# First transfers, first decays and one weight load in another order, in an encoder on eight cores

## The chip, the cores and the metric

The kernel runs on the 8 cores of one Trainium2 chip. Each core takes one sequence of the batch (2048 tokens of 1024 numbers) and all the weights; no core waits for another, but they read the same memory. The time is the device time of the slowest core, in microseconds, and the median of three runs stands for the kernel.

On a core TensorE (PE) multiplies, ScalarE (ACT) and VectorE (DVE) work element by element, SyncE (SP) issues transfers, and GpSimd (POOL) issues here only those transfers that turn float32 in memory into bfloat16 on the chip, which is all the weights.

## The reference

```python
def _gla_mixer(x, w_in, w_gate_up, b_gate, gn, w_out):
    q, k, v, r, gl = split(x @ w_in)
    log_a = log_sigmoid(gl @ w_gate_up + b_gate) / 16
    # per chunk of 64 tokens: cum = cumsum(log_a), tot = its last row
    k_dec = k * exp(tot - cum);  upd = k_dec^T v
    state = exp(tot) * state + upd;  o = q @ state      # one state per head
    return (rmsnorm_per_head(o) * gn * silu(r)) @ w_out

x = x + gla_mixer(rmsnorm(x, a_norm), ...)       # layer 0
x = x + conv_ffn(rmsnorm(x, f_norm[0]), ...)
x = x + short_conv_mixer(rmsnorm(x, b_norm), ...) # layer 1
x = x + conv_ffn(rmsnorm(x, f_norm[1]), ...)
return rmsnorm(x, final_norm)
```

## The kernel before, in words

The residual stream X stays on the chip, as 16 tiles of 128 tokens. The work goes through five stages in one fixed order: gated attention, feed-forward 0, the short convolution, feed-forward 1, the last norm. There is no planner: each engine runs its instructions in the order in which the program text calls them, and a call adds a semaphore wait for whatever its buffers still need. SP and POOL are such orders too: a wait on one of them holds back every transfer that stands behind it.

**The start** (`gla_start`, `gla_first`). SP loads tile 0 of X, the constants, the norm's weights (gamma) and tiles 1 to 3. It then waits until the query weights Wq have landed, loads tiles 4 to 7 and the small vectors, waits for the key weights Wk, and goes on with the output weights. POOL loads the small gate-down weights Wg, then Wq, then the gate-up weights (WGU), waits for tile 5 of X, and loads Wr, Wk and Wv.

A tile is normalized in steps (`norm_tile`): ACT squares and sums it (L331) and makes the reciprocal root (L333, L335), DVE multiplies (L351), PE transposes it in eight pieces (`turn_pe`, L373), and ACT (even tiles, L294) or DVE (odd tiles, L295) copies the result to XN. Four tiles make a segment. For segment 0 follow the gate-down projection (`g_gate`: PE L729, ACT L742), the log-sigmoids of a tile (`g_softplus`: PE L765, ACT L767 and L769), its decays (`g_decay`: PE L777 and L784, ACT L788 and L789) and the queries (`g_q`: PE L729 with wq, 8 matmuls for each of 4 heads, ACT L748). After that come tiles 4 to 7 in the same way, the queries of segment 1, the output gate (Wr, 128 matmuls) and the scan, whose first key step has DVE at L797.

**The convolution** (`sconv`). The norms before it are made while feed-forward 0 ends, a tile at a time; each tile is transposed by a DMA of SP (L142), not by PE. The weights lie in a ring of 16 slots on POOL's queue. They come in four groups of three loads (input, gate and hidden part, 0.5 MB each), six slots a group from the start of either half. A group serves 8 units of 24 matmuls (L555): for two column blocks, each of the four quarters of the tokens. Quarter 4 needs tiles 12 to 15. The second group's loads wait for nothing but its slots, which the last matmuls of feed-forward 0 leave free.

Of the kernel before, what the change touches and what calls it, by code (L numbers as in the profile page):

```python
# [34 lines left out]
NTT = T // 128  # L35
# [155 lines left out]
class Prog:  # L191
# [333 lines left out]
    def sconv(self, next_tile):  # L525
        nc = self.nc
        Y, bY = [], []
        for hh, off in ((0, A_HA), (1, A_HB)):
            t, bufs = self.at("sc_y", off, [128, KC, 1024], BF16, KC * 2)
            Y.append(t)  # L530
            bY.append(bufs)
        Cs, bC, A, bA, Bs, bB, Zb, bZ = [], [], [], [], [], [], [], []
        for i in range(2):
            for (ts, bs, off, n) in ((Cs, bC, 0, 512), (A, bA, 4096, 512), (Bs, bB, 8192, 512), (Zb, bZ, 12288, 514)):
                t, (bf,) = self.at("sc_s", A_S1 + off + i * (2048 if n == 512 else 2080), [128, n], F32)
                ts.append(t)
                bs.append(bf)
        win = self.b_w_in.rearrange("(kc p) c -> p kc c", p=128)
        wout = self.b_w_out.rearrange("(j p) c -> j p c", p=128)
        cw = lambda tap, j: self.vcol("b_conv%d" % tap, j)  # L540
        NB = 2
        for j0 in range(0, KC, NB):
            self.ring.align()
            ws = [self.ring.load(win[:, :, sg * D + j0 * 128: sg * D + (j0 + NB) * 128], 128, [KC, NB * 128])
                  for sg in range(3)]
            for jb in range(NB):
                j = j0 + jb
                for tt in range(4):
                    s = tt % 2
                    pb = [self.bank() for _ in range(3)]  # L550

                    def mm(w, bank):
                        ins = None
                        for kc in range(KC):
                            ins = nc.tensor.matmul(self.PS[:, bank, :], w.ap[:, kc, jb * 128:(jb + 1) * 128],  # L555
                                                   self.xn(kc, tt * 4), start=(kc == 0), stop=(kc == KC - 1))
                        return ins
                    for sg in range(3):
                        self.pe.op(self.bXN[tt * 4:tt * 4 + 4] + ws[sg].buf, [self.bPS[pb[sg]]],
                                   lambda: mm(ws[sg], pb[sg]))  # L560
                    self.act.op([self.bPS[pb[1]]], [bC[s]], lambda: nc.scalar.copy(Cs[s][:], self.PS[:, pb[1], :]))
                    self.act.op([self.bPS[pb[0]]], [bB[s]], lambda: nc.scalar.copy(Bs[s][:], self.PS[:, pb[0], :]))
                    if tt == 0:
                        self.dve.op([], [bZ[s]], lambda: nc.vector.memset(Zb[s][:, 0:2], 0.0))
                    else:
                        self.act.op([bZ[1 - s]], [bZ[s]], lambda: nc.scalar.copy(
                            Zb[s][:, 0:2], Zb[1 - s][:, 512:514]))
                    self.dve.op([bC[s], self.bPS[pb[2]]], [bZ[s]], lambda: nc.vector.tensor_tensor(
                        Zb[s][:, 2:514], Cs[s][:], self.PS[:, pb[2], :], ALU.mult))
                    self.act.op([bZ[s]], [bA[s]], lambda: nc.scalar.activation(  # L570
                        A[s][:], Zb[s][:, 2:514], AF.Copy, scale=cw(2, j)))
                    self.dve.op([bZ[s], bA[s]], [bA[s]], lambda: nc.vector.scalar_tensor_tensor(
                        A[s][:], Zb[s][:, 1:513], cw(1, j), A[s][:], ALU.mult, ALU.add))
                    self.dve.op([bZ[s], bA[s]], [bA[s]], lambda: nc.vector.scalar_tensor_tensor(
                        A[s][:], Zb[s][:, 0:512], cw(0, j), A[s][:], ALU.mult, ALU.add))
                    self.dve.op([bA[s], bB[s]], [bY[tt // 2][j * 2 + tt % 2]], lambda: nc.vector.tensor_tensor(
                        Y[tt // 2][:, j, tt % 2 * 512:(tt % 2 + 1) * 512], A[s][:], Bs[s][:], ALU.mult))
        self.ring.align()
        wo = [self.ring.load(wout[kc], 128, [D]) for kc in range(KC)]
        for i in range(NTT):  # L580
            self.proj_tile(Y[i // 8], [bY[i // 8][k * 2 + i // 4 % 2] for k in range(KC)], wo, KC, i, i % 8)
            if i >= 1:
                next_tile(i - 1)
        next_tile(NTT - 1)

    def gla_start(self):

        nc = self.nc
        xv = self.x.rearrange("(i p) d -> i p d", p=128)
        win = self.a_w_in.rearrange("(kc p) c -> p kc c", p=128)  # L590
# [2 lines left out]
        self.dve.op([], [self.bones], lambda: nc.vector.memset(self.cst[:, 1:2], 1.0))  # L593
        self.sp.dma(self.X[:, 0, :], xv[0], [], self.bX[0])
        self.sp.dma(self.consts[:], self.consts_d, [], [self.bconst])
        self.load_gamma("a_norm")
        for i in range(1, 4):
            self.sp.dma(self.X[:, i, :], xv[i], [], self.bX[i])

        XNB, bXNB = self.at("xnb", A_XNB, [128, KC, 1024], BF16, 8)  # L600
# [29 lines left out]
        self.bSRs = [self.bSR, bsr, self.bSR, self.bSR]  # L630

        self.pool.dma(self.Wg[:], win[:, :, 3072:3088], [], [self.bWg])
        self.pool.dma(self.Wq[:], win[:, :, 0:512], [], self.bWq)
        self.dve.op([], [self.bWGU], lambda: nc.vector.memset(self.WGU[:], 0.0))
        self.pool.dma(self.WGU[0:17, :], self.a_wgu, [], [self.bWGU])
        self.dve.op([], [self.bGL], lambda: nc.vector.memset(self.GL[:], 0.0))
        self.dve.op([], [self.bGL], lambda: nc.vector.memset(self.GL[0:17, :], 1.0))
        self.dve.op([], [self.bones], lambda: nc.vector.memset(self.onesV[:], 1.0 / DV))
        self.dve.op([self.bconst], [self.bones], lambda: nc.vector.tensor_copy(self.identb[:], self.ident))
        self.sp.wait(self.bWq[0].w)  # L640
        for i in range(4, 8):
            self.sp.dma(self.X[:, i, :], xv[i], [], self.bX[i])
        self.sp.dma(self.vecs[:], self.vecs_d, [], [self.bvecs])
# [45 lines left out]
    def gla_first(self):  # L689

        st = [self.norm_tile("a_norm", i, True) for i in range(3)]
        self.turn_pe(st[0])
        st.append(self.norm_tile("a_norm", 3, True))
        for i in range(1, 4):
            self.turn_pe(st[i])
        self.g_gate(0)
        self.g_softplus(0)
        self.g_q(0, 0)
        self.g_q(0, 1)
        self.g_softplus(1)  # L700
        self.g_decay(0)
        self.g_q(0, 2)
        self.g_q(0, 3)
        st = [self.norm_tile("a_norm", i, True) for i in range(4, 7)]
        self.g_decay(1)
        self.turn_pe(st[0])
        st.append(self.norm_tile("a_norm", 7, True))
        for i in range(1, 4):
            self.turn_pe(st[i])
        for j in range(HEADS):  # L710
            self.g_q(1, j)
        for jh in range(2):
            for sg in range(2):
                for j in range(4 * jh, 4 * jh + 4):
                    self.g_r(sg, j)
        self.dve.op([], self.bS, lambda: self.nc.vector.memset(self.S[:], 0.0))
        self.late_wo()
        self.singles = (0, 1, 2, 3)
# [355 lines left out]
```

How the kernel before makes its waits and increments, by code:

```python
    def wait(self, tok):  # L78
        if tok is None:
            return
        if self.seen.get(tok.sem, 0) >= tok.val:
            return
        self.eng.wait_ge(tok.sem, tok.val)
        self.seen[tok.sem] = tok.val
# [12 lines left out]
    def done(self, ins, reads, writes):  # L97
        self.n += 1
        ins.then_inc(self.sem, 1)
        tok = Tok(self.sem, self.n)
        for b in reads:
            b.r[self.sem] = tok
        for b in writes:
            b.w = tok
            b.r = {}
        return tok
# [13 lines left out]
    def wait(self, tok):  # L120
        if tok is None:
            return
        if self.seen.get(tok.sem, 0) >= tok.val:
            return
        self.eng.wait_ge(tok.sem, tok.val)
        self.seen[tok.sem] = tok.val
# [1 line left out]
    def dma(self, out, in_, reads, writes, extra_waits=(), transpose=False):  # L128
        for t in extra_waits:
            self.wait(t)
        for b in reads:
            self.wait(b.w)
        for b in writes:
            self.wait(b.w)
            for t in b.r.values():
                self.wait(t)
        k = self.i % len(self.sems)
        self.i += 1
        self.cnt[k] += 16
        sem = self.sems[k]
        if transpose:
            self.eng.dma_start_transpose(out=out, in_=in_).then_inc(sem, 16)
        else:
            self.eng.dma_start(out=out, in_=in_).then_inc(sem, 16)
        tok = Tok(sem, self.cnt[k])
        for b in reads:
            b.r[sem] = tok
        for b in writes:
            b.w = tok
            b.r = {}
        return tok
```

## Time and profile before

| what | us |
|---|---|
| median of the three runs | 1510.04 (1509.15 to 1588.21) |
| the profiled execution | 1510.03 |
| its span, first to last instruction, slowest core | 1508.7 |
| spans of the eight cores | 1499.3 to 1508.7 |
| PE busy on the slowest core | 1446.9 (96%) |

Lines such as L729 are those of the kernel before. "Idle ... <- X" after a row says how long the engine stood still ahead of it and what ended that. Times within the execution count from the first instruction of that core.

### The profile page before, as it was taken

The numbers are of one execution on the slowest core, as the hardware profiler recorded it, in microseconds if no ns is written. First come the engines' busy times: TensorE is split into PE (matmuls) and PEld (weight loads), VectorE is DVE, ScalarE is ACT, GpSimd is POOL, SyncE is SP. The second block draws the span as 40 slices with busy tenths as digits, with TensorE's granted clock in tenths as the row PEclk, the third lists the DMA queues.
The fourth block names the chain that finished last, engine by engine and source line by source line (L and its number), as shares of the span: only waits on it lengthen the run. The fifth ranks groups of instructions, "written<-read, shape, count | busy, mean of one in ns | idle before, by whom it ended". The sixth has DMA issues, their size and how long they took to land.

```text
span 1508.7 us, 19954 instructions; the slowest of 8 cores (1499.3 to 1508.7 us)
## 1 busy us (share of the span) xinstructions
PE 1446.9 (96%) x6960; PEld 659.1 (44%) x6960; DVE 808.8 (54%) x992; ACT 649.0 (43%) x1071; POOL 68.3 (5%) x102
## 2 busy tenths in 40 slices
PE   4799999987999999999999899999999999999998
PEld 2344444433444444444444344444444444444443
DVE  2336714765555445545567455566555345545567
ACT  4456656765442044204455333344543034304454
POOL 1000000000100000000000000100010000000000
PEclk9899999998999999999999999999999999999999
DMA  8931110171613033302347323355333022202214
GB/s 180 202 127 22 22 43 13 30 91 42 92 29 56 0 43 50 52 10 38 49 71 97 51 35 42 57 92 90 57 57 56 1 43 50 41 16 43 49 42 182
DMA packets 120338, 89.12 MB, mean 59 GB/s; under 512 B 62495, under 2 KB 107824, under 8 KB 120240
## 3 DMA queue, kind: packets, MB, share of 16 engines
q0 software_dynamic: 54336, 49.34, 22.8%
q1 hardware_dynamic: 65904, 38.50, 10.4%
q8 instruction: 58, 0.95, 0.3%
q14 instruction: 40, 0.33, 0.1%
HBM read 114.09 MB, written 8.39 MB: 81 GB/s over the span
## 4 chain that ended last, share of the span: by engine, by line
PE 90%; ACT 3%; DVE 3%; DMA 2%; issue 2%; SPq 0%; ACTq 0%; DVEq 0%
PE PS L478 39%; PE PS L406 27%; PE PS L729 11%; PE PS L555 10%; ACT xtm L331 1%; DMA xnb_u<-xtm 1%; DMA X<-x 1%; DVE gl_s_u L827 1%; PE PS L777 1%; PE PS L819 1%; DVE PS L875 1%; PE PS L784 1%; PE PS L848 0%; PE PS L765 0%; DVE xtm L351 0%
## 5 line engine op out<-in xcount | busy, mean ns | idle before, releaser
L406 PE MATMUL PS<-wring_u,ffn_h_u 128*128 128x512 bf16 x1408 | 304.9, 379 | 0.0
L478 PE MATMUL PS<-xna_u,wring_u 128*128 128x512 bf16 x1344 | 293.8, 380 | 2.6 <-DVE ffn_h_u L511 2.6
L478 PE MATMUL PS<-xnb_u,wring_u 128*128 128x512 bf16 x1344 | 292.0, 379 | 0.0
L413 DVE TENSOR_TENSOR X<-X,PS 128x512 f32<-128x512 f32 x256 | 173.9, 686 | 158.0 <-PE PS L406 157.9
L497 ACT ACTIVATE ffn_a_u<-PS,vecs_sb 128x1024 f32<-128x1024 f32 x88 | 98.0, 1114 | 277.5 <-PE PS L478 277.5
L406 PEld LDWEIGHTS PS<-wring_u,ffn_h_u 128*128 128x128 bf16 x1408 | 137.8, 98 | 166.1
L478 PEld LDWEIGHTS PS<-xna_u,wring_u 128*128 128x128 bf16 x1344 | 131.8, 98 | 162.6 <-issue 5.2
L478 PEld LDWEIGHTS PS<-xnb_u,wring_u 128*128 128x128 bf16 x1344 | 131.5, 98 | 158.6
L510 ACT ACTIVATE ffn_a_u<-ffn_a_u 128x1024 f32<-128x1024 f32 x88 | 93.0, 1057 | 229.6 <-DVE ffn_a_u L506 229.6
L511 DVE TENSOR_TENSOR ffn_h_u<-ffn_a_u,PS 128x1024 bf16<-128x1024 f32 x88 | 107.5, 1222 | 125.3 <-ACT ffn_a_u L510 116.5
L504 DVE SCALAR_TENSOR_TENSOR ffn_a_u<-ffn_g_u,vecs_sb,ffn_a_u 128x1024 f32<-128x1024 f32 x88 | 113.0, 1285 | 79.5 <-ACT ffn_g_u L503 74.3
L506 DVE SCALAR_TENSOR_TENSOR ffn_a_u<-ffn_g_u,vecs_sb,ffn_a_u 128x1024 f32<-128x1024 f32 x88 | 113.0, 1284 | 9.2
L331 ACT ACTIVATE xtm<-X 128x1024 bf16<-128x1024 f32 x80 | 84.4, 1055 | 69.2 <-DVE X L413 60.0
L351 DVE SCALAR_TENSOR_TENSOR xtm<-X,rst,gamma 128x1024 bf16<-128x1024 f32 x64 | 81.6, 1281 | 35.4 <-ACT rst L335 32.6
L555 PE MATMUL PS<-xnb_u,wring_u 128*128 128x512 bf16 x384 | 86.0, 384 | 4.1 <-DMA xnb_u<-xtm 4.1
L498 ACT COPY ffn_g_u<-PS 128x1024 f32<-128x1024 f32 x88 | 88.5, 1005 | 0.0
L555 PE MATMUL PS<-xna_u,wring_u 128*128 128x512 bf16 x384 | 84.2, 379 | 0.0
L406 PE MATMUL PS<-wo_u,gl_of_u 128*128 128x512 bf16 x256 | 61.5, 396 | 4.7 <-DVE gl_of_u L876 4.7
L729 PE MATMUL PS<-wv_u,xnb_u 128*128 128x512 bf16 x256 | 60.4, 380 | 0.0
L555 PEld LDWEIGHTS PS<-xnb_u,wring_u 128*128 128x128 bf16 x384 | 37.9, 99 | 50.9 <-issue 6.7
L827 DVE SCALAR_TENSOR_TENSOR gl_s_u<-gl_s_u,dec,PS 128x256 f32<-128x256 f32 x128 | 52.8, 476 | 9.7 <-PE PS L819 9.7
L555 PEld LDWEIGHTS PS<-xna_u,wring_u 128*128 128x128 bf16 x384 | 37.5, 98 | 45.3
(97 smaller groups left out, 1047.1 us busy)
## 6 DMA issues: line engine op xcount, KB each, us to landing
wring_u<-f_w_up POOLq DMA_DIRECT2D x14, 1024.0 KB, 11.7
wring_u<-f_w_down POOLq DMA_DIRECT2D x44, 256.0 KB, 7.3
X<-x SPq DMA_DIRECT2D x16, 512.0 KB, 9.4
out<-X SPq DMA_DIRECT2D x16, 512.0 KB, 2.6
wring_u<-f_w_up POOLq DMA_DIRECT2D x8, 768.0 KB, 10.3
wring_u<-b_w_in POOLq DMA_DIRECT2D x12, 512.0 KB, 8.0
X<-a_w_out SPq DMA_DIRECT2D x8, 512.0 KB, 14.9
gamma<-gam SPq DMA_DIRECT2D x5, 512.0 KB, 8.6
```

The source lines that it names most:

```text
L331: self.act.op(self.bX[i], [self.bXTM[s], self.bSS[s]], lambda: nc.scalar.activation(self.XTM[s][:], self.X[:, i, :], AF.Square, accum_out= ...
L406: ins = nc.tensor.matmul(self.PS[:, b, :], Y[:, k, yi * 128:(yi + 1) * 128], w[k].ap[:, n * 512:(n + 1) * 512], start=(k == 0), stop=(k == ...
L413: lambda: nc.vector.tensor_tensor(xs, xs, self.PS[:, b, :], ALU.add))
L478: ins = nc.tensor.matmul(self.PS[:, bank, :], blk.ap[:, kc, q * 128:(q + 1) * 128], self.xn(kc, hh * 8 + t * 4), start=(kc == 0), stop=(kc ...
L497: self.act.op(bg, [bA[s]], lambda: nc.scalar.activation(a[:], psg, AF.Copy, scale=cw(2, j)))
L498: self.act.op(bg, [bG[s]], lambda: nc.scalar.copy(gb[:, 2:2 + 1024], psg))
L504: self.dve.op([bG[s], bA[s]], [bA[s]], lambda: nc.vector.scalar_tensor_tensor(a[:], gb[:, 1:1025], cw(1, j), a[:], ALU.mult, ALU.add))
L506: self.dve.op([bG[s], bA[s]], [bA[s]], lambda: nc.vector.scalar_tensor_tensor(a[:], gb[:, 0:1024], cw(0, j), a[:], ALU.mult, ALU.add))
L510: self.act.op([bA[s]], [bA[s]], lambda: nc.scalar.activation(a[:], a[:], AF.Silu))
L511: self.dve.op([bA[s]] + bu, [bH[hh][jj + jb]], lambda: nc.vector.tensor_tensor(H[hh][:, jj + jb, :], a[:], psu, ALU.mult))
L555: ins = nc.tensor.matmul(self.PS[:, bank, :], w.ap[:, kc, jb * 128:(jb + 1) * 128], self.xn(kc, tt * 4), start=(kc == 0), stop=(kc == KC - 1))
L729: ins = nc.tensor.matmul(out(ps), w(kc), rhs_tile(kc), start=(kc == 0), stop=(kc == KC - 1))
```

## The change

Four things move, and nothing is computed otherwise.

1. SP loads tile 1 of X ahead of gamma. POOL loads the gate-up weights ahead of Wq, and issues Wq only when tile 1 has landed. SP's wait ahead of tiles 4 to 7 is for tile 2 and no longer for Wq.
2. Both softplus steps and both decays of tiles 0 and 1 come ahead of the queries of segment 0.
3. The norms, transposes and copies of tiles 4 to 7 stand one by one between those queries, not all behind them.
4. In the convolution POOL waits, ahead of the second group of weights, until the transpose of tile 15 has landed.

```diff
@@ sconv
         for j0 in range(0, KC, NB):
             self.ring.align()
+            if j0 == NB:
+                self.pool.wait(self.bXN[NTT - 1].w)
             ws = [self.ring.load(win[:, :, sg * D + j0 * 128: sg * D + (j0 + NB) * 128], 128, [KC, NB * 128])
                   for sg in range(3)]
@@ gla_start
         self.sp.dma(self.consts[:], self.consts_d, [], [self.bconst])
+        self.sp.dma(self.X[:, 1, :], xv[1], [], self.bX[1])
         self.load_gamma("a_norm")
-        for i in range(1, 4):
+        for i in range(2, 4):
             self.sp.dma(self.X[:, i, :], xv[i], [], self.bX[i])
...
-        self.pool.dma(self.Wq[:], win[:, :, 0:512], [], self.bWq)
         self.dve.op([], [self.bWGU], lambda: nc.vector.memset(self.WGU[:], 0.0))
         self.pool.dma(self.WGU[0:17, :], self.a_wgu, [], [self.bWGU])
+        self.pool.wait(self.bX[1][0].w)
+        self.pool.dma(self.Wq[:], win[:, :, 0:512], [], self.bWq)
...
-        self.sp.wait(self.bWq[0].w)
+        self.sp.wait(self.bX[2][0].w)
         for i in range(4, 8):
@@ gla_first
         self.g_softplus(0)
-        self.g_q(0, 0)
-        self.g_q(0, 1)
         self.g_softplus(1)
         self.g_decay(0)
+        st = [self.norm_tile("a_norm", 4, True)]
+        self.g_decay(1)
+        self.g_q(0, 0)
+        self.turn_pe(st[0])
+        st.append(self.norm_tile("a_norm", 5, True))
+        self.g_q(0, 1)
+        self.turn_pe(st[1])
+        st.append(self.norm_tile("a_norm", 6, True))
         self.g_q(0, 2)
+        st.append(self.norm_tile("a_norm", 7, True))
         self.g_q(0, 3)
-        st = [self.norm_tile("a_norm", i, True) for i in range(4, 7)]
-        self.g_decay(1)
-        self.turn_pe(st[0])
-        st.append(self.norm_tile("a_norm", 7, True))
-        for i in range(1, 4):
-            self.turn_pe(st[i])
+        self.turn_pe(st[2])
+        self.turn_pe(st[3])
```

PE, from the gate-down projection to the queries of segment 1, before and then with the change (where L729, L765, L777 and L784 have become L737, L773, L785 and L792):

```order
L729 MATMUL PS<-xnb_u_52,gl_wg_u_61 16x512 x8
L765 MATMUL PS<-gl_wgu_u_60,gl_gl_u_59 128x512
L729 MATMUL PS<-xnb_u_52,wq_u_53 128x512 x16
L765 MATMUL PS<-gl_wgu_u_60,gl_gl_u_59 128x512
L777 MATMUL PS<-gl_sp_u_58,consts_sb 128x512
L784 MATMUL PS<-consts_sb,gl_sp_u_58 128x2 x4
L729 MATMUL PS<-xnb_u_52,wq_u_53 128x512 x16
L777 MATMUL PS<-gl_sp_u_58,consts_sb 128x512
L784 MATMUL PS<-consts_sb,gl_sp_u_58 128x2 x4
L373 MATMUL PS<-identb,xtm 128x128 x32
L729 MATMUL PS<-xnb_u_52,wq_u_53 128x512 x32
```

```order
L737 MATMUL PS<-xnb_u_52,gl_wg_u_61 16x512 x8
L773 MATMUL PS<-gl_wgu_u_60,gl_gl_u_59 128x512 x2
L785 MATMUL PS<-gl_sp_u_58,consts_sb 128x512
L792 MATMUL PS<-consts_sb,gl_sp_u_58 128x2 x4
L785 MATMUL PS<-gl_sp_u_58,consts_sb 128x512
L792 MATMUL PS<-consts_sb,gl_sp_u_58 128x2 x4
L737 MATMUL PS<-xnb_u_52,wq_u_53 128x512 x8
L373 MATMUL PS<-identb,xtm 128x128 x8
L737 MATMUL PS<-xnb_u_52,wq_u_53 128x512 x8
L373 MATMUL PS<-identb,xtm 128x128 x8
L737 MATMUL PS<-xnb_u_52,wq_u_53 128x512 x16
L373 MATMUL PS<-identb,xtm 128x128 x16
```

The 32 query matmuls of segment 0 no longer stand between the decays, and the transposes of tiles 4 and 5 stand between the queries; those of tiles 6 and 7 still come last.

ACT with the change, the same stretch from the gate's copy on (L767, L769, L788, L789 and L748 have become L775, L777, L796, L797 and L756):

```order
L777 ACTIVATE gl_sp_u_58<-gl_sp_u_58,cst 128x512
L796 ACTIVATE gl_sp_u_58<-PS 128x512
L797 ACTIVATE dec<-PS 128x4x2
L331 ACTIVATE xtm,ss<-X 128x1024
L333 ACTIVATE rst<-ss,cst 128x1
L335 ACTIVATE rst<-rst 128x1
L796 ACTIVATE gl_sp_u_58<-PS 128x512
L797 ACTIVATE dec<-PS 128x4x2
L756 ACTIVATE gl_qt_u_65<-PS 128x512
L294 COPY xnb_u_52<-PS 128x8x128
```

The norm of tile 4 stands between the two decays, ahead of all query evictions; before, all four evictions stood ahead of it.

POOL at the start of the program, as a difference:

```order
 L144 DMA gl_wg_u_61<-a_w_in 128x8x16
+L144 DMA gl_wgu_u_60<-a_wgu 17x512
 L144 DMA wq_u_53<-a_w_in 128x8x512
-L144 DMA gl_wgu_u_60<-a_wgu 17x512
 L144 DMA wr_u_56<-a_w_in 128x8x512 x2
```

Only the gate-up weights change their place; the two new waits of POOL stand ahead of Wq here and ahead of the fourth load of b_w_in later.

## Rows read from the trace of the kernel before

**Rows 1.** Page, part 1, slowest core: busy time, share and instructions.
```profile
PE 1446.9 (96%) x6960; PEld 659.1 (44%) x6960; DVE 808.8 (54%) x992; ACT 649.0 (43%) x1071; POOL 68.3 (5%) x102
```

**Rows 2.** Spans and granted clock of three cores.
```profile
core 1: 1508.7 us, clock 0.989
...
core 3: 1499.3 us, clock 0.990
core 4: 1506.2 us, clock 0.989
```

**Rows 3.** Timeline, core 1, 0 to 52 us: start, length, engine, line, operation.
```profile
5.78 1.28 ACT L331 ACT_TABLE_LOAD   x1 [5.78 <-DMA X<-x]
...
14.65 1.06 ACT L331 ACTIVATE xtm<-X 128x1024 bf16<-128x1024 f32 x1 [0.71 <-DMA X<-x]
...
22.70 3.57 PE L729 MATMUL PS<-xnb_u,gl_wg_u 128*16 128x512 bf16 x8 [1.05 <-DVE xnb_u L295]
...
27.70 5.02 PE L729 MATMUL PS<-xnb_u,wq_u 128*128 128x512 bf16 x16
...
32.96 1.13 PE L777 MATMUL PS<-gl_sp_u,consts_sb 128*128 128x512 f32 x2
...
38.94 1.05 ACT L331 ACTIVATE xtm<-X 128x1024 bf16<-128x1024 f32 x1
...
42.29 0.61 PE L373 MATMUL PS<-identb,xtm 128*128 128x128 bf16 x8 [2.30 <-DVE xtm L351]
...
51.13 8.69 PE L729 MATMUL PS<-xnb_u,wq_u 128*128 128x512 bf16 x32 [0.94 <-DVE xnb_u L295]
```

**Rows 4.** Timeline, core 3: the same two projections.
```profile
20.13 3.23 PE L729 MATMUL PS<-xnb_u,gl_wg_u 128*16 128x512 bf16 x8 [1.05 <-DVE xnb_u L295]
...
46.63 8.81 PE L729 MATMUL PS<-xnb_u,wq_u 128*128 128x512 bf16 x32 [0.94 <-DVE xnb_u L295]
```

**Rows 5.** Groups, core 1, 22.6 to 51.1 us: busy, mean ns, idle before.
```profile
L351 DVE SCALAR_TENSOR_TENSOR xtm<-X,rst,gamma 128x1024 bf16<-128x1024 f32 x4 | 5.1, 1284 | 21.3 <-ACT rst L335 21.3
...
L769 ACT ACTIVATE gl_sp_u<-gl_sp_u,cst 128x512 f32<-128x512 f32 x2 | 1.4, 722 | 0.2
```

**Rows 6.** Timeline, core 1, start of the convolution.
```profile
818.91 10.52 PE L555 MATMUL PS<-xna_u,wring_u 128*128 128x512 bf16 x48
...
819.67 2.62 POOL L144 DMA_DIRECT2D wring_u<-b_w_in  x3 [46.64 <-PE PS L406]
...
838.66 7.03 PE L555 MATMUL PS<-xnb_u,wring_u 128*128 128x512 bf16 x24 [4.05 <-DMA xnb_u<-xtm]
```

**Rows 7.** Timeline, core 3, the same unit as the last of rows 6.
```profile
830.98 5.34 PE L555 MATMUL PS<-xnb_u,wring_u 128*128 128x512 bf16 x24 [1.36 <-DMA xnb_u<-xtm]
```

**Rows 8.** Timeline, core 4: queries of segment 1, and that unit.
```profile
48.23 8.85 PE L729 MATMUL PS<-xnb_u,wq_u 128*128 128x512 bf16 x32 [0.94 <-DVE xnb_u L295]
...
835.38 7.78 PE L555 MATMUL PS<-xnb_u,wring_u 128*128 128x512 bf16 x24 [4.23 <-DMA xnb_u<-xtm]
```

**Rows 9.** Issues, core 1, 803 to 819 us: count, median us to landing.
```profile
xnb_u<-xtm SPq DMA_TRANSPOSE x6, 3.1
```

**Rows 10.** Issues, core 1, 818 to 840 us: KB each, median us to landing.
```profile
wring_u<-b_w_in POOLq DMA_DIRECT2D x3, 512.0 KB, 13.0
...
xnb_u<-xtm SPq DMA_TRANSPOSE x3, 13.1
```

**Rows 11.** Issues, core 1 (tile 1 of X, then first 100 us): KB each, median us to landing.
```profile
X<-x SPq DMA_DIRECT2D x1, 512.0 KB, 9.6
...
wv_u<-a_w_in POOLq DMA_DIRECT2D x2, 1024.0 KB, 41.5
...
wq_u<-a_w_in POOLq DMA_DIRECT2D x1, 1024.0 KB, 18.9
```

**Rows 12.** Windows, core 1: length, busy PE, PEld, DVE, ACT, POOL; clock, DMA share, GB/s.
```profile
20.00:22.50 2.50, 1.01 (x8) 0.77 (x8) 1.79 (x3) 0.13 (x1) 0.00 (x0) 1.00 0.18 27
```

**Rows 13.** Timeline, core 1: first key step of the scan.
```profile
89.28 0.69 DVE L797 TENSOR_TENSOR gl_kd_u<-PS,gl_sp_u 128x512 bf16<-128x512 f32 x1 [6.75 <-PE PS L729]
```

## The prediction, made before the changed kernel ran

> **What bounds the kernel now.** I read busy times first: PE works 1446.9 of 1508.7 us on the slowest core [rows 1]. So only what lets PE stand still, or run at the lower of its two clock levels, can be won, and there are some 60 us of it. The timeline then shows two places that the change touches: the first 51 us, and the start of the convolution.
>
> To see how a microsecond won there reaches the end, I set the cores beside each other. Call Q the start of segment 1's queries, and S what is lost at the convolution's fourth quarter: the idle time, and what its 24 matmuls take beyond the 5.34 us of core 3 [rows 7]. Core 1: Q 51.13 [rows 3], S = 4.05 + 7.03 - 5.34 = 5.74 [rows 6]. Core 3: Q 46.63 [rows 4], S 1.36 [rows 7]. Core 4: Q 48.23, S = 4.23 + 7.78 - 5.34 = 6.67 [rows 8]. Span less Q and S [rows 2] is 1451.8, 1451.3 and 1451.3. The rest of the program takes the same 1451.5 us on every core, and a core's span is **1451.5 + Q + S**. The slowest core is simply that with the largest Q + S, and what is won in either is won in full.
>
> **The convolution's weights behind the last transpose.** Six transposes issued alone took 3.1 us each [rows 9]. The three issued beside the second group of weights (POOL issues it at 819.67 [rows 6]) took 13.1 [rows 10], and PE waited 4.05 us for the last. That wait also lowered the clock: 7.03 us for 24 matmuls is 293 ns each, against 219 in the 48 before it (10.52 us). With the change the queue is empty when tile 15's transpose is issued. Its data are ready about 4.3 us after 818.91 (the last addition 1 us, a norm on ACT 1.8, DVE 1.3, and hand-overs), at 823.2, so it lands at about 826.4. PE wants it 24 x 3 matmuls, 15.7 us, after 818.91, at 834.6. S becomes 0 on every core: **-5.7 us** on core 1, -6.7 on core 4, -1.4 on core 3. The added wait delays the second group from 819.7 to about 826.5. Behind it on POOL stand only later weights, which wait for the first group's slots, 8 x 5.18 = 41 us later, anyway. At 13.0 us a load with its three side by side [rows 10] it lands near 840, and is first used after 8 x 5.18 us, at 860. So the wait costs nothing, and 20 us of cover are left.
>
> **First transfers.** The gate projection starts 8.05 us after the norm of tile 2 (14.65 to 22.70 [rows 3]): ACT's chain of tile 2, a copy, tile 3, its transpose and copy. Tile 2 was what came late: tile 0 was there at 5.78, tile 1 at 2.45 + 9.6 = 12.05 [rows 11], tile 2 at 14.65, three loads of 0.5 MB (gamma among them) in 8.9 us, 3.0 each, with Wq beside them from 2.6 on. Now Wq stays out until tile 1 has landed, for one of these three loads and part of the next. ACT itself cannot be ready for tile 2 before 5.78 + 1.28 + two norms of 1.77 (1.06 for the square [rows 3] and 0.7 for its small steps), 10.6 us. So the gate starts at 18.7 at the earliest and at 22.70 if nothing is won. No row decides between them; I take the middle, 20.8, for the slowest core: **-1.9 us**. Gamma behind tile 1 costs at most 1 to 2 us on tile 0's DVE step, and tile 0 has the time of tile 2's arrival to hide in.
>
> The wait for tile 2 in place of Wq closes a hole: from 20 to 22.5 us the DMA engines were 0.18 busy [rows 12], because tiles 4 to 7 were issued only after Wq. They now come before 25 us, and all that queues behind them (Wr, Wk, the output weights, Wv) some 2 to 3 us earlier. That matters since PE gets ahead too: the first key step needed the DVE folds of the output weights done, and DVE had 6.75 us to spare [rows 13]. With PE 4 us and the loads 2 to 3 us earlier, some 5 are left; no cost.
>
> **Decays first, norms between.** From gate to Q it took 28.43 us on core 1 and 26.50 on core 3 [rows 3, 4]. The difference is the clock: core 1 needed 5.02 us for 16 query matmuls, 8 of them at the lower level (1.2 GHz, 427 ns), the later ones at 216. Now I lay the new order on the same durations, counted from the gate's start. Gate and its copy to 4.2; softplus 0 and 1 on PE from 4.5; ACT exponentials and logarithms (0.60, and 0.72 [rows 5]) to 6.6 and 7.9. Decay 0 on PE 6.8 to 8.7, its two evictions to 9.4; norm 4 on ACT to 11.2, decay 1's evictions to 11.9. PE has decay 1 to 10.5, queries 0 to 12.2. DVE does tile 4 to 12.6 (1.28 [rows 5]), PE turns it, ACT copies to 14.4, norm 5 to 16.2, DVE to 17.5. Transpose 5 (0.61 [rows 3]) to 18.4 holds up queries 2 to 20.1; eviction to 20.7; norm 7 to 22.5; DVE 23.9, transpose 24.7, copy and hand-over: **Q is 25.8 us after the gate** at the full clock. The old order laid out in the same way gives 26.4, so the method is good to some tenths. Moving the norms forward wins so little because each norm now waits behind a query eviction, which waits for PE, which waits for the transpose before it.
>
> What the clock does decides the rest. The trace of before has no decay at the lower level. Bounds: unchanged (1.13 us for L777 [rows 3]) or doubled, which with decay 1 adds up to 1.5 us. Queries 0 at the lower level add 1.7. I take 1.0 of these 3.2, since core 1 came slow out of the gate and core 3 did not [rows 3, 4], and the chip is as slow as its slowest core: 26.8 us, which is -1.6 on core 1.
>
> The last piece is the clock at Q. The 32 query matmuls take 8.69 us [rows 3] where 32 x 0.216 are 6.9: the 11 us ahead of them hold only four transposes and end at the lower level. In the new order PE stands still for at most 2.7 us (queries 1 to transpose 5) before Q. That gives 0 to 1.8 back; I take 0.6.
>
> On the clock there is a rule that speaks against this order. The Trainium skill (TensorE: Matmul & The Clock Gate, HAM oscillation) says that the lower clock is the resting state and that PE waiting between short bursts falls back to it. By it, thin bursts of softplus and decay without queries between them would stay slow, which is the first rival below.
>
> **The sum.** Q = 20.8 + 26.8 = 47.6, S = 0, less 0.6: 1451.5 + 47.0 = 1498.5 us of span. The profiled execution was 1.3 us longer than its span (1510.03 to 1508.7) and equal to the median of 1510.04. So **1499.8 us**, 10.2 us less. Chance 0.64, its own range 1495.5 to 1502.5 (gate at 19.4 to 21.7, stage 25.8 to 28, clock at Q).
>
> **Rivals.**
> 1. *The start wins nothing, the convolution all* (0.17). The stage runs at the lower clock throughout: decays +1.5, four queries +1.7 each, transposes +0.4 each, of which about 6 us lie on the chain: Q = 20.8 + 31.8 = 52.6 at worst, 50 to 51 if more than half is slow. 1451.5 + 50.5 + 1.3 = **1503.3**, 1502.5 to 1505.5. For it: core 1 entered its queries at the lower level. Against it: between decay 0 and transpose 5 PE is nearly always busy.
> 2. *The convolution's stall stays* (0.07): something else slows the last transposes. 47 + 5.7 + 1451.5 + 1.3 = **1505.5**. Against it speaks how sharply 3.1 us turns into 13.1 with the weights.
> 3. *Slower than before: Wq comes last* (0.04). Wq is now issued at about 9 us, behind tile 1, and meets six more loads of SP. It is needed 10.5 us after the gate, at 31; before it took 18.9 us with four loads beside it [rows 11], and would land at 28, or 32 with the two more. But Wv, behind a full queue, took 41.5. If Wq took that, it lands at 50.5, Q is 50.5 + 15.3 = 65.8 and the time **1519**. It is slower than before from a landing at 41.6 on (Q + S was 56.9). For it: tiles 4 to 7 no longer wait for Wq. Against it: they are 2 MB, and done by 22.
> 4. *More than forecast* (0.08): tile 2 so early that ACT bounds, gate at 18.8, stage 25.8, full clock at Q: 1451.5 + 44.6 - 1.8 + 1.3 = **1495.6**, with 1493 as its end.
>
> **The numbers.** The time is the forecast's 1499.8. The range 1494.5 to 1505.5 leaves out the end of rival 4, half of 2 and all of 3, with the forecast's own errors about 0.15. A measurement of this kernel tells about 2% (30 us) from no change; none of the cases comes near that, as S and Q together hold only 57 us: faster 0.01, same 0.98, slower 0.01.
>
> **What would show it.** In the changed trace: no idle time at the fourth quarter, its 24 matmuls in 5.34 us, and transposes at 3.1 us to the last; the second group issued near 826 and no wait for it. Gate at 20 to 21.5 us, Q 26 to 27.5 later, tiles 4 to 7 landed before 25 us. Span less Q again near 1451.5 on each core. The forecast is wrong if PE waits for Wq, if gamma holds up tile 0 by more than 2 us, or if the queries run at 427 ns throughout.

## The result, and the profile after

| | before | after |
|---|---|---|
| median, us | 1510.04 | 1506.46 |
| ratio, 95% interval | | 0.9974 [0.9966, 0.9982] |
| profiled execution, its span | 1510.03, 1508.7 | 1504.55, 1503.2 |
| spans of the eight cores | 1499.3 to 1508.7 | 1496.9 to 1503.2 |
| mean start of the gate projection, G | 21.7 | 21.0 |
| mean of Q - G | 27.2 | 30.3 |
| mean Q | 48.9 | 51.3 |

The change saves 3.6 us of the 10.2 forecast, and the time lies above the range of 1494.5 to 1505.5. The last three rows are means over the eight cores, each read from its timeline. A few executions of either kernel ran at a lower clock and took up to 1789.32 us; the ratios leave them out. The convolution gave what it should. The start lost 2.4 us in Q.

The page of the changed kernel, part 1, slowest core (answers to [rows 1]):

```profile
PE 1450.8 (97%) x6960; PEld 661.0 (44%) x6960; DVE 808.6 (54%) x992; ACT 648.5 (43%) x1071; POOL 68.3 (5%) x102
```

PE is busy 3.9 us longer than in [rows 1], with the same 6960 instructions. The two pages show different cores, but core 5 itself had 1445.0 us before, 5.8 less. Nothing was added, so the same instructions took longer. That is the first sign of the lower clock level.

Spans and granted clock of three cores (answers to [rows 2]):

```profile
core 1: 1500.8 us, clock 0.989
...
core 5: 1503.2 us, clock 0.991
...
core 7: 1496.9 us, clock 0.996
```

Timeline of the changed kernel, slowest core 5, 19 to 60 us: start, length, engine, line, operation, idle time ahead (answers to [rows 3]):

```profile
19.61 3.57 PE L737 MATMUL PS<-xnb_u,gl_wg_u 128*16 128x512 bf16 x8 [1.05 <-DVE xnb_u L295]
...
24.10 1.00 PE L773 MATMUL PS<-gl_wgu_u,gl_gl_u 32*128 32x512 bf16 x2 [0.92 <-ACT gl_gl_u L750]
...
26.44 2.05 PE L785 MATMUL PS<-gl_sp_u,consts_sb 128*128 128x512 f32 x2 [1.33 <-ACT gl_sp_u L777]
...
28.27 1.71 PE L792 MATMUL PS<-consts_sb,gl_sp_u 128*128 128x2 f32 x8
29.84 2.05 PE L785 MATMUL PS<-gl_sp_u,consts_sb 128*128 128x512 f32 x2
...
31.69 1.71 PE L792 MATMUL PS<-consts_sb,gl_sp_u 128*128 128x2 f32 x8
...
33.26 3.57 PE L737 MATMUL PS<-xnb_u,wq_u 128*128 128x512 bf16 x8
...
36.62 1.06 PE L373 MATMUL PS<-identb,xtm 128*128 128x128 bf16 x8
...
37.48 2.58 PE L737 MATMUL PS<-xnb_u,wq_u 128*128 128x512 bf16 x8
...
42.05 0.84 PE L373 MATMUL PS<-identb,xtm 128*128 128x128 bf16 x8 [2.00 <-DVE xtm L351]
...
42.69 5.10 PE L737 MATMUL PS<-xnb_u,wq_u 128*128 128x512 bf16 x16
...
51.67 8.54 PE L737 MATMUL PS<-xnb_u,wq_u 128*128 128x512 bf16 x31 [0.94 <-DVE xnb_u L295]
```

Read the lengths, not only the gaps. A decay's two L785 matmuls take 2.05 us where before they took 1.13 [rows 3]. The eight queries at 33.26 take 3.57 us, 427 ns each, which is the 1.2 GHz level; at 216 ns they would take 1.9. The transpose at 36.62 takes 1.06, against 0.61. PE has no idle time from 26.44 to 39 us, yet the level rises only within the queries at 37.48. On core 1 the window view shows the granted clock for the same work (columns as in [rows 12]):

```profile
23.00:26.00 3.00, 0.75 (x3) 0.12 (x2) 0.00 (x0) 1.94 (x4) 2.91 (x4) 1.00 0.96 266
26.00:36.00 10.00, 9.79 (x28) 5.83 (x29) 1.28 (x1) 4.03 (x10) 1.47 (x2) 0.50 1.10 159
```

In the second window half the clock is granted, while PE is 98% busy. The first window shows that core 1 had been at the full level before, with PE mostly waiting, and lost it at 26 us. Its two softplus matmuls, between the gate and the decays, show the same; core 5 took 1.00 us for them:

```profile
24.08 0.59 PE L773 MATMUL PS<-gl_wgu_u,gl_gl_u 32*128 32x512 bf16 x2 [0.92 <-ACT gl_gl_u L750]
...
26.21 2.04 PE L785 MATMUL PS<-gl_sp_u,consts_sb 128*128 128x512 f32 x2 [1.54 <-ACT gl_sp_u L777]
```

Cores 1, 4 and 6 are like this: up at the end of the gate, down at the first decay. On the other five the level had not been up at all. So there are two ways into the slow decays, and all eight cores took one of them.

On core 5 the window from 26 to 36 us says 1.00 although its matmuls have the lengths of core 1. In the first 40 us the granted clock can thus be missing from the record, and the duration of a known instruction is the safer sign.

The convolution of the changed kernel, core 5 (answers to [rows 6, 8]):

```profile
819.33 10.52 PE L558 MATMUL PS<-xna_u,wring_u 128*128 128x512 bf16 x48
...
827.69 2.62 POOL L144 DMA_DIRECT2D wring_u<-b_w_in  x3 [54.23 <-DMA xnb_u<-xtm]
...
829.69 10.52 PE L558 MATMUL PS<-xnb_u,wring_u 128*128 128x512 bf16 x48
```

And the issues of its stretch from 815 to 842 us (answers to [rows 10]):

```profile
wring_u<-b_w_in POOLq DMA_DIRECT2D x3, 512.0 KB, 13.4
...
xnb_u<-xtm SPq DMA_TRANSPOSE x4, 3.1
```

The fourth quarter now runs within the 48 matmuls from 829.69, with no wait and at 219 ns each. The last four transposes take 3.1 us, and the weights come 8 us later than before without anyone waiting for them.

### The profile page after: what moved, and what is told of

Its sections match the earlier page's. It is cut to its first block, busy times and chain, and to the rows that moved or that the text cites. A ratio compares the mean times of both kernels' runs of the same rounds, so it can differ in the third digit from the quotient of the medians.

```text
span 1503.2 us, 19957 instructions; the slowest of 8 cores (1496.9 to 1503.2 us)
## 1 busy us (share of the span) xinstructions
PE 1450.8 (97%) x6960; PEld 661.0 (44%) x6960; DVE 808.6 (54%) x992; ACT 648.5 (43%) x1071; POOL 68.3 (5%) x102
## 3 DMA queue, kind: packets, MB, share of 16 engines
q0 software_dynamic: 54336, 49.34, 25.8%
## 4 chain that ended last, share of the span: by engine, by line
PE 91%; ACT 3%; DVE 3%; issue 2%; DMA 1%; ACTq 0%; DVEq 0%; SPq 0%
PE PS L478 39%; PE PS L406 27%; PE PS L558 11%; PE PS L737 11%; ACT xtm L331 1%; PE PS L785 1%; DVE gl_s_u L835 1%; PE PS L792 1%; PE PS L827 1%; DVE PS L883 1%; DVE xtm L351 0%; PE PS L773 0%; PE PS L856 0%; DMA X<-x 0%; PE PS L373 0%
## 5 line engine op out<-in xcount | busy, mean ns | idle before, releaser
L478 PEld LDWEIGHTS PS<-xnb_u,wring_u 128*128 128x128 bf16 x1344 | 131.6, 98 | 158.5
L737 PE MATMUL PS<-wv_u,xnb_u 128*128 128x512 bf16 x256 | 62.3, 389 | 0.0
L835 DVE SCALAR_TENSOR_TENSOR gl_s_u<-gl_s_u,dec,PS 128x256 f32<-128x256 f32 x128 | 52.9, 476 | 10.5 <-PE PS L827 10.5
L805 DVE TENSOR_TENSOR gl_kd_u<-PS,gl_sp_u 128x512 bf16<-128x512 f32 x16 | 11.1, 692 | 86.8 <-PE PS L737 77.9
```

What stands on the lines that cost most here:

```text
L478: ins = nc.tensor.matmul(self.PS[:, bank, :], blk.ap[:, kc, q * 128:(q + 1) * 128], self.xn(kc, hh * 8 + t * 4), start=(kc == 0), stop=(kc ...
L737: ins = nc.tensor.matmul(out(ps), w(kc), rhs_tile(kc), start=(kc == 0), stop=(kc == KC - 1))
```

## The experiments

All times are medians; the ratio is to the kernel before on the same chip, which measured 1510.0 to 1510.2. The theory after the result: the convolution's wait is the whole gain, and the new compute order brings the decays to the lower clock. The rival: the transfers, with Wq issued late, are at fault. The texts written ahead of each run call the eight kernels below e1 to e8, in the order in which they stand here.

### The convolution's wait alone, and the start alone

```diff
 # first: before, plus
+            if j0 == NB:
+                self.pool.wait(self.bXN[NTT - 1].w)
 # second: the change, less these two lines
```

> The kernel before, with only the new wait ahead of the convolution's second weights. Theory (the stall was real and is cured, and the new start gives some of it back through the low clock): S is 0 on all cores, Q stays as before (up to 51 to 52 us), so 1451.5 + 51.2 + 1.3 = 1503 to 1505 us, ratio 0.9955 to 0.997, a little faster than the full change (1506.5). Rival (the start is neutral or a gain, and the convolution's wait gives less than its 4 to 6 us): 1507 to 1509, slower than the full change.

> The full change without the convolution's wait. Theory: S is back (4 to 6.7 us on some cores) and Q is 51 to 53 on the slowest core, so 1509 to 1512 us, ratio 1.000 to 1.0015: no gain at all. Rival: 1506 to 1508, the start carries the gain that was measured.

Measured: the convolution alone **1504.84 us, 0.9966 [0.9953, 0.9980]**; the start alone **1511.69 us, 1.0008 [0.9999, 1.0018]**. Both as the theory said. With the wait alone no core stands still at the fourth quarter. Without it every core does (1.1 to 3.2 us), and on five of them the 24 matmuls slow down afterwards, as on core 3 of the second kernel:

```profile
838.18 8.30 PE L555 MATMUL PS<-xnb_u,wring_u 128*128 128x512 bf16 x24 [3.18 <-DMA xnb_u<-xtm]
```

That is 3.18 + 8.30 - 5.34 = 6.1 us lost. The two parts are separable, and the start brings nothing.

### The start taken apart: new transfers, new order

```diff
 # first: the change, but gla_first as before
 # second: the change, but gla_start as before
```

> The new transfers at the start and the convolution's wait, with the old order of decays, queries and norms. Theory: the gate starts 1 to 1.5 us earlier on the slow cores, the stage from gate to Q takes 26.5 to 28.5 as before, Q is 48 to 50: 1501 to 1503 us, the best of the four. Rival (the later Wq or the earlier tiles 4 to 7 hurt): queries wait for Wq, 1505 or more.

> The old transfers, with the new order of decays, queries and norms and the convolution's wait. Theory: the decays run at the lower clock (2.05 and 1.71 us instead of 1.1 and 0.95), the stage takes 29.5 to 32, Q is 51 to 54: 1505 to 1508 us, slower than e1 by 2 or 3. Rival (the order itself wins 1 to 3 us and the transfers lose them): 1500 to 1502.

Measured: new transfers with the old order **1507.60 us, 0.9985 [0.9976, 0.9995]**, so the rival was right and the theory wrong. New order with the old transfers **1505.98 us, 0.9976 [0.9966, 0.9986]**, within the theory's range. Against 1504.84 for neither, the transfers cost 2.8 us and the order 1.1. The first interval meets that of the convolution alone only at its edge, the second shares half of it, so only the transfers' loss is fairly certain. The two do not add up either: together, in the change, they cost 1.6 (1506.46). The timeline of the first, core 7:

```profile
22.41 3.48 PE L734 MATMUL PS<-xnb_u,gl_wg_u 128*16 128x512 bf16 x8 [1.05 <-DVE xnb_u L295]
...
30.01 6.51 PE L734 MATMUL PS<-xnb_u,wq_u 128*128 128x512 bf16 x16 [2.83 <-DMA wq_u<-a_w_in]
...
36.77 1.13 PE L782 MATMUL PS<-gl_sp_u,consts_sb 128*128 128x512 f32 x2
```

The queries wait for Wq (0.6 to 2.8 us on every core), and then most of the 16 run at the low level here (6.51 us, 407 ns each). POOL issued Wq at 8.9 to 10.9 us, behind tile 1, instead of 2.6, and it took 17.0 to 20.1 us, as long as before. In the change no core waits for Wq: the decays stand first and take so long. The decay behind the queries is quick, 1.13. The second, core 1, has the opposite picture:

```profile
29.36 2.05 PE L783 MATMUL PS<-gl_sp_u,consts_sb 128*128 128x512 f32 x2 [1.54 <-ACT gl_sp_u L775]
31.20 1.71 PE L790 MATMUL PS<-consts_sb,gl_sp_u 128*128 128x2 f32 x8
32.76 2.06 PE L783 MATMUL PS<-gl_sp_u,consts_sb 128*128 128x512 f32 x2
```

So the slow decays come from the order, whatever the transfers do. On six cores both decays are slow from their start, on cores 3 and 7 from within the first (core 7 is shown in the last section).

### The clock itself: filler ahead of the decays

The changed kernel, with 104 matmuls of 128 columns of no use, into an unused bank, ahead of, between and behind the transposes of tiles 0 to 3 and around the gate and the softplus.

```diff
+        self.warm(36)
         self.turn_pe(st[0])
+        self.warm(14)
...
         self.g_gate(0)
+        self.warm(7)
         self.g_softplus(0)
         self.g_softplus(1)
+        self.warm(11)
```

> The full change with small matmuls added that nobody reads (identity by identity, 128 columns): 36 ahead of the first transpose, 14 after each of the first three, 8 after the fourth, 7 after the gate projection, 11 after the softplus matmuls. They do no work of the reference. Theory (what the new order lost is the lower clock): the decays run at the full clock (L785 near 1.0 to 1.1 us, L792 0.95), gate to Q takes 25.8 to 27 us instead of 30.3, Q is 46.5 to 49: 1499 to 1503 us, 3 to 5 below the full change. Rival (the chain of waits costs it whatever the clock): stage 29 or more, 1506 or more, since the filler only adds work.

Measured: **1499.39 us, 0.9931 [0.9918, 0.9944]**, 7 us less than the change. More work on PE made the kernel faster. Not all of it is won at the start. The slowest cores of the two profiled executions (0 here, 5 there) differ by 5.1 us: Q is 49.41 instead of 51.67, 2.3 us less, and the rest of the program took 1448.7 us instead of 1451.5, another 2.8 (last section). Core 5 of it:

```profile
19.63 1.89 PE L754 MATMUL PS<-xnb_u,gl_wg_u 128*16 128x512 bf16 x8 [0.60 <-DVE xnb_u L295]
...
24.57 1.10 PE L802 MATMUL PS<-gl_sp_u,consts_sb 128*128 128x512 f32 x2 [0.83 <-ACT gl_sp_u L794]
25.50 0.95 PE L809 MATMUL PS<-consts_sb,gl_sp_u 128*128 128x2 f32 x8
26.32 1.10 PE L802 MATMUL PS<-gl_sp_u,consts_sb 128*128 128x512 f32 x2
...
45.05 8.75 PE L754 MATMUL PS<-xnb_u,wq_u 128*128 128x512 bf16 x32 [0.94 <-DVE xnb_u L295]
```

The gate starts at the same 19.6 us as in the change and lasts 1.89 instead of 3.57; Q comes 25.42 us after it, not 32.06, and at 45.05. The prediction had laid out 25.8 for the full clock, but with the slow gate in it; with a quick one that is 24.1, and cores 2 and 6, where no query ahead of Q is slow either, took 23.96 and 23.83. Core 5 has slow queries on its way (5.11 us for 16 instead of 3.62). Five cores have quick decays like this one (Q - G 23.8 to 25.4), except that on some Q's own queries are quicker. On cores 0, 1 and 3 the level fell again as the decays began, and Q - G was 28.07 on each. Core 0, timeline:

```profile
26.28 1.94 PE L802 MATMUL PS<-gl_sp_u,consts_sb 128*128 128x512 f32 x2 [0.83 <-ACT gl_sp_u L794]
28.01 1.71 PE L809 MATMUL PS<-consts_sb,gl_sp_u 128*128 128x2 f32 x8
29.58 2.05 PE L802 MATMUL PS<-gl_sp_u,consts_sb 128*128 128x512 f32 x2
```

One kernel thus holds both cases: slow decays and 8 slow queries behind them cost 4.1 to 4.2 us of Q - G against cores 2 and 6. The theory holds on five cores, and on three the filler did not keep the level up.

### The decays between the queries, without filler

```diff
         self.g_softplus(1)
-        self.g_decay(0)
         st = [self.norm_tile("a_norm", 4, True)]
-        self.g_decay(1)
         self.g_q(0, 0)
-        self.turn_pe(st[0])
         st.append(self.norm_tile("a_norm", 5, True))
         self.g_q(0, 1)
-        self.turn_pe(st[1])
+        self.turn_pe(st[0])
         st.append(self.norm_tile("a_norm", 6, True))
-        self.g_q(0, 2)
+        self.g_decay(0)
+        self.turn_pe(st[1])
         st.append(self.norm_tile("a_norm", 7, True))
-        self.g_q(0, 3)
+        self.g_q(0, 2)
         self.turn_pe(st[2])
+        self.g_decay(1)
+        self.g_q(0, 3)
         self.turn_pe(st[3])
```

> The full change with a third order: both softplus steps, then queries, norms, transposes and decays alternating, a decay never ahead of the first two query projections. Theory (PE has to be kept busy while ACT works, and norms belong behind work that PE already has): the stage takes 22.6 us at the full clock by the same laying-out, 25 to 27 with part of it at the lower clock; Q is 46 to 48.5, but Wq is needed 6 us after the gate and lands at 27 to 29, some 1 us late: 1499 to 1502 us. Rival (the late Wq or tiles 4 and 5 hold ACT and PE): 1504 to 1507.

Measured: **1497.43 us, 0.9916 [0.9902, 0.9930]**, better than the theory's range. Its slowest core, 6:

```profile
22.45 3.57 PE L737 MATMUL PS<-xnb_u,gl_wg_u 128*16 128x512 bf16 x8 [1.05 <-DVE xnb_u L295]
...
28.67 5.01 PE L737 MATMUL PS<-xnb_u,wq_u 128*128 128x512 bf16 x16 [0.72 <-DMA wq_u<-a_w_in]
33.87 0.61 PE L373 MATMUL PS<-identb,xtm 128*128 128x128 bf16 x8 [0.20 <-DVE xtm L351]
34.31 1.08 PE L785 MATMUL PS<-gl_sp_u,consts_sb 128*128 128x512 f32 x2
...
44.75 7.07 PE L737 MATMUL PS<-xnb_u,wq_u 128*128 128x512 bf16 x32 [0.94 <-DVE xnb_u L295]
```

Eight of the 16 first queries pay for the low level (5.01 us, as in [rows 3]; on other cores up to 14), and all behind them is quick: the decay takes 1.08, the four transposes 0.61 each, and the queries of segment 1 take 7.07 instead of 8.69. Q - G is 22.1 to 24.3 on the eight cores, a good microsecond less even than on the filler's five quick cores.

### Wq not held back for tile 1

```diff
-        self.pool.wait(self.bX[1][0].w)
         self.pool.dma(self.Wq[:], win[:, :, 0:512], [], self.bWq)
```

Once with the old compute order, once with the decays between the queries.

> As e3 (new transfers, old order, convolution's wait), but Wq is not held back for tile 1. Theory (e3 lost 0.6 to 2.8 us on the wait for Wq and then the clock): the first query starts 4.5 to 5 us after the gate again, gate near 21.5, stage 26.5 to 29: Q 48 to 50.5, 1502 to 1505 us, 2 or 3 below e3 and level with e1. Rival (it is tiles 4 to 7, issued early, that slow Wq): the queries still wait for Wq, 1506 to 1508.

> The order of e6 and the transfers of e7, with the convolution's wait. Theory: Wq lands before it is needed at gate + 6 us, tiles 4 to 7 near gate + 4: Q 45.5 to 48, 1498 to 1501 us, the best version. Rival: as e6, or the scan now waits for loads that did not get earlier (first key step, Wv), 1502 to 1505.

Measured: old order **1506.97 us, 0.9980 [0.9970, 0.9990]**: the theory was wrong, the rival right. Decays between **1496.99 us, 0.9917 [0.9903, 0.9931]**: the best version of all, though no interval parts it from 1497.43. It came out below the theory's range, and not by the theory: seven cores still wait 0.3 to 2.2 us for Wq. In the first, core 7, issues from 0 to 40 us and the timeline of POOL and PE:

```profile
wq_u<-a_w_in POOLq DMA_DIRECT2D x1, 1024.0 KB, 25.6
```

```profile
3.13 0.91 POOL L144 DMA_DIRECT2D wq_u<-a_w_in  x1
...
28.83 5.29 PE L733 MATMUL PS<-xnb_u,wq_u 128*128 128x512 bf16 x16 [0.41 <-DMA wq_u<-a_w_in]
```

Wq is issued 0.5 us later than before, and lands after 25.6 us instead of 18.9 [rows 11]; on the eight cores it is 23.3 to 25.8 instead of 17.3 to 19.4. It is there at 28.7 us, no earlier than with POOL's wait (25.9 to 29.9): what is won at the issue is lost on the way. What is left of the new transfers is that tiles 4 to 7 start without waiting for Wq. The other differences add no bytes, so by elimination it is these 2 MB beside it that make Wq late. The wait for Wq, which the prediction read as a hole, had kept them away from it. In the change Wq lands late because it is issued late; here, because it has company. The Trainium skill (DMA: Bandwidth & Descriptors, Queues, rings and completion order) says that a DMA engine takes turns between the queue rows that have work for it. By that, SP's loads slow POOL's though they stand in another queue; the trace agrees, with 25.6 us against 18.9.

## Why the prediction was wrong, point by point

- **Convolution: right.** Forecast -5.7 us on the slowest core, and 1504.3 if nothing else changed; measured alone 1504.84. Tile 15's transpose landed 8.4 us after the first unit began (forecast 7.5), the weights took 13.4 us (13.0), and no one waited for them.
- **Q + S as the measure: right where it counts.** On core 5 the span less Q is 1503.2 - 51.67 = 1451.5, as on three others. On cores 0, 2, 3 and 7 it is 1445.3 to 1449.5 (below); none of them is the slowest.
- **First transfers: the size was off.** I took 1.9 us at the gate; the mean went from 21.7 to 21.0. That Wq would cost nothing behind the decays was right: no core of the changed kernel waits for it. But this is no free gain: where the queries stand first, Wq is needed 5 us after the gate and not 10.5, and it comes 0.4 to 2.9 us too late on every core of two kernels.
- **Decays first, norms between: the step that failed.** The miss on core 5 is all in Q: 51.67 against 47.0. The gate was 1.2 us early, the stage 32.06 instead of 26.8, and the 0.6 at Q did not come: -1.2 + 5.3 + 0.6 = 4.7. The median missed by 6.7; the other 2.0 are that the profiled execution, at 1504.55, was faster than the median of 1506.46, and no trace shows where. The stage was laid out at 25.8 with 1.0 us taken for the clock. Against that layout the decays ran 3.1 us late, query 0 another 1.7 and queries 2 and 3 1.5: 6.3 in all. Two errors lie in it. The bounds were too narrow: a decay is its two L777 matmuls and its eight small ones of L784, and the two kinds together went from 1.8 us (34.31 to 36.07 with the decays between) to 3.4 (26.44 to 29.84 in the change), twice, so that these and query 0 could cost 5 us and not 3.2. And of what I allowed I took a third, on the ground that core 1 had come slow into its queries and core 3 had not. That was the wrong question. The level was up before the first query on six cores of before, core 3 among them, as its timeline shows behind a gate of 3.23 us [rows 4]:

```profile
24.58 3.63 PE L729 MATMUL PS<-xnb_u,wq_u 128*128 128x512 bf16 x16
```

There 16 queries followed 4.5 us after the gate's start, and the granted clock stayed full until 38 to 42 us on those six. In the change softplus, waits and decays followed, and the level was gone (cores 1, 4, 6) or never came (the others) until 8 to 12 queries had run slowly. I asked how slow the decays would be, and not what would then raise the level or keep it.
- **The rule that spoke against the order held for the time, and half for the reason.** I gave the Trainium skill's rule (TensorE: Matmul & The Clock Gate, HAM oscillation), that PE waiting between short bursts falls back to the lower clock, and beside it rival 1 a chance of 0.17. By rival 1 the stage takes 31.8 us; it took 29.3 to 32.1. Its 1503.3 us was too low by 3.2: its Q was 50.5 and core 5's 51.67, and the median lies 1.9 above the profiled execution. The trace agrees with the rule on cores 1, 4 and 6, where the level fell after waits of 0.92 and 1.54 us around short work. It does not cover what came next: PE was 98% busy for 10 us and still at half the clock.
- **Rivals 2, 3 and 4**: no stall was left in the convolution, no core waited for Wq, and the gate came at 18.8 on no core.

## What to carry to other kernels

When a change puts other work in front of the first long run of bf16 matmuls, price that work at the lower clock level whole, not in part: read where the level rose and what followed at once and kept it up, and ask whether that still follows. A wait on one transfer may be what gives another the memory to itself; before removing it, ask who is needed sooner. And two parts that are sold as one should be timed apart: here one line was worth 5 us and the rest nothing, until its order was changed once more.

## What the runs showed of the hardware

**The decays did not raise the clock.** From 26.44 to 36.6 us core 5 of the changed kernel has no idle time and stays at the low level, through two decays and eight queries, and four of the next eight are slow too (2.58 us). Over the eight cores, 8 to 12 slow queries follow the decays before the level rises. In the kernels with queries first, it was up before the first query and stayed up on 11 cores of 32, and on the others 7 to 14 of them were slow. So the 7 us of float32 decays ahead of them had saved none. Nor did it stay up through them: on core 7 of the kernel with the new order and the old transfers, the level was high as the decays began and low at the second:

```profile
27.85 1.15 PE L783 MATMUL PS<-gl_sp_u,consts_sb 128*128 128x512 f32 x2 [1.54 <-ACT gl_sp_u L775]
28.80 1.70 PE L790 MATMUL PS<-consts_sb,gl_sp_u 128*128 128x2 f32 x8
30.36 2.05 PE L783 MATMUL PS<-gl_sp_u,consts_sb 128*128 128x512 f32 x2
```

Which property of the decays it is (their type, their two columns) was not tried.

**The fall needs no decays.** It also came in kernels where queries stand first but have to wait for Wq. Core 3 of the kernel with new transfers and old order, windows from the softplus on and then within its first queries:

```profile
24.50:27.50 3.00, 0.75 (x4) 0.32 (x4) 0.00 (x0) 1.32 (x2) 3.00 (x4) 1.00 0.97 230
28.00:30.50 2.50, 2.50 (x7) 0.90 (x6) 0.00 (x0) 0.50 (x1) 0.00 (x0) 0.50 1.21 197
```

It waited 2.25 us for Wq, ran two queries at 214 ns, and then 8 at 426. The level fell like this, during the wait or within the first queries, on three cores of that kernel and on five of the one with the old order and Wq not held back. On core 6 of the first and core 1 of the second it was up too, the wait was only 0.8 us, and it stayed. So a rival is open for the falls at the decays: that PE had little to do ahead of them, whatever came next. The runs show that the decays did not bring the level back, and not that they took it down.

**The clock also differed 200 us later.** On cores 2, 3 and 7 of the changed kernel the rest took 5 to 6 us less. Windows of core 5 and then of core 7, 250 to 400 us (columns as in [rows 12]):

```profile
250.00:300.00 50.00, 46.01 (x259) 20.57 (x258) 30.70 (x51) 34.29 (x70) 0.00 (x0) 0.93 0.17 32
300.00:350.00 50.00, 42.10 (x258) 19.43 (x257) 34.16 (x56) 34.84 (x69) 3.50 (x4) 0.97 0.71 84
350.00:400.00 50.00, 41.20 (x175) 17.55 (x174) 27.61 (x29) 25.53 (x34) 3.90 (x6) 0.93 0.23 36
```

```profile
250.00:300.00 50.00, 46.62 (x278) 22.31 (x279) 35.48 (x60) 36.38 (x71) 1.20 (x2) 1.00 0.17 27
300.00:350.00 50.00, 41.23 (x256) 18.84 (x254) 33.34 (x52) 35.10 (x66) 2.31 (x3) 1.00 0.60 87
350.00:400.00 50.00, 40.45 (x177) 17.66 (x178) 26.95 (x28) 24.59 (x33) 3.91 (x6) 0.93 0.39 63
```

Core 7 has neither of the first two losses: 0.07 and 0.03 of 50 us are 5.0 (an estimate), of the 6.0 between them (1451.5 and 1445.5). In the three kernels with the convolution's wait and the order of before, the rest took 1450.6 to 1452.4 us on all cores; with the changed order or the decays between, 1445.2 to 1451.6, differing by core. Why is open. In the changed kernel the slowest cores had none of it, so it did not help there. In the filler kernel every core had 2 to 5 us of it, so the 7 us that this kernel gained are not a measure of the start alone.

**Not settled.** Why in the filler kernel the level fell on three cores and held on five; its rows up to there differ only in when it rose. Whether the transfers of before, with the decays between the queries, would save the 0.7 to 2.7 us that the queries still wait for Wq in that order: that kernel was written but never timed. The same goes for the best version with filler ahead of its transposes, which would show whether its slow gate (3.57 us) still costs anything.
